# Attention layer in rounds: one head pair's projections between the scores of the pair ahead

### What is the reference?

```python
proj = h @ w_in                       # q, k, v of 3 groups, and z (1024 columns)
for g, (window, dilation) in enumerate(((128, 1), (512, 4), (2048, 16))):
    q = rms_norm(qkv[:, :, g, 0], q_norm[g])
    k = rms_norm(qkv[:, :, g, 1], k_norm[g])
    o, lse = dilated_window_group(q, k, v, window, dilation, slopes)   # ALiBi, causal
wts = softmax(stack(lses), axis=0)    # the groups merged by their denominators
o = sum(wts[..., None] * stack(outs), axis=0)
y = (o * silu(z)) @ w_out
```

### Which lines change?

Layer 1 now runs in 9 rounds of 36 slots. In each slot of round r TensorE makes one q, k or v pass of pair r and after it one or two score packs of pair r-1, with the product by v two packs later; round 0 has projections alone and round 8 attention alone. For that q, k and v of two pairs are held at once, the packs of a head are ordered so that one accumulator bank is finished at a time (two banks, and 16 pack buffers instead of 4), and the sum of squares of one slot is taken in the middle of the next slot's pass. The z projections of all pairs are made before the rounds and silu(z) is written to the place of the gated result. To make room, x is stored to DRAM before the rounds and read back for the end. VectorE scales and gates the numerators in place and masks packs of equal blocks in one instruction. The output weights are loaded and scaled during round 8.

The core of the diff; in functions that are rewritten only the new lines are shown:

```diff
-PACKS = [(g, p) for g in range(3) for p in packs_of(g)]
+PACKS = [(0, p) for p in packs_of(0)]
+for _r in range(4):
+    PACKS += [(1, p) for p in packs_of(1)[2 * _r:2 * _r + 2]] + [(2, packs_of(2)[_r])]
 NPK = len(PACKS)
...
+    UNITS += [("v", _g, 0, 0), ("qk", _g, 0, 0), ("qk", _g, 0, 1), ("v", _g, 0, 1), ("qk", _g, 0, 2), ("qk", _g, 0, 3),
+              ("v", _g, 0, 2), ("qk", _g, 1, 0), ("v", _g, 0, 3), ("qk", _g, 1, 1), ("qk", _g, 1, 2), ("qk", _g, 1, 3)]
+NU = len(UNITS)
+QK_ORDER = [u for u in UNITS if u[0] == "qk"]
+V_ORDER = [u for u in UNITS if u[0] == "v"]
+VT_AT = {12 * _g + p: [4 * _g + b for b in bs] for _g in range(3) for p, bs in ((9, (0,)), (10, (1, 2)), (11, (3,)))}
+PV_LAG = 2
+NSLOT0, NSLOT1 = 10, 6
+def packs_at(it, u):
+    if it == 0:
+        return range(0)
+    n = 2 * NPK
+    return range(n * (it - 1) + u * n // NU, n * (it - 1) + (u + 1) * n // NU)
+def passes_behind(p):
+    p -= PV_LAG
+    if p < 0 or p % NPK < NP0 or (p % NPK - NP0) % 3 != 2:
+        return []
+    return [4 * (p // NPK) + (p % NPK - NP0) // 3]
...
         pe_norm_t(e, 1, 1, xn1)
         pe_out0(e, 3)
         pe_norm_t(e, 1, 2, xn1)
+        pe_z1(e, 0)
         pe_norm_t(e, 1, 3, xn1)
+        for t4 in range(1, 4):
+            pe_z1(e, t4)
+    def pe_z1(e, t4):
...
+        e.wait_ge(s_hTa, 16 + 8 * (t4 + 1))
+        for hp in range(8):
+            n = 8 * t4 + hp
+            if n >= 4:
+                e.wait_ge(s_z1, n - 3)
+            for dc in range(8):
+                w = zall[:, dc, hp * 128:(hp + 1) * 128] if hp < 6 else zall2[:, dc, (hp - 6) * 128:(hp - 5) * 128]
+                r = e.matmul(banks[2 + n % 4][:, :], lhsT=w, rhs=hT[:, dc, t4 * 512:(t4 + 1) * 512], start=(dc == 0),
+                             stop=(dc == 7))
+            r.then_inc(s_zp, 1)
+    def act_z1(e, t4):
+        e.wait_ge(s_o0, 8 * (t4 + 1))
+        for hp in range(8):
+            n = 8 * t4 + hp
+            e.wait_ge(s_zp, n + 1)
+            e.activation(out=uT[:, hp, t4 * 512:(t4 + 1) * 512], in_=banks[2 + n % 4][:, :], func=AF.Silu).then_inc(s_z1, 1)
...
+        for tt in range(NT):
+            e.wait_ge(s_x1, 2 * (tt + 1))
+            e.dma_start(out=x1_d[tt], in_=xs[:, tt, :]).then_inc(d_xst, 16)
...
+    def pe_unit(e, s):
+        hp, (kind, g, j, t) = unit_at(s)
...
+            e.wait_ge(s_z1, 32)
+        if s >= 3:
+            if qk_at(s - 3) is not None:
+                e.wait_ge(s_qk, qk_at(s - 3) + 1)
...
+                e.wait_ge(s_vcp, v_at(s - 3) + 1)
+        if s % 12 == 0:
+            e.wait_ge(d_w1[g], 16 * (hp + 1))
+        c0 = 256 if kind == "v" else 128 * j
+        for dc in range(8):
+            if dc == 4:
+                pe_norm(e, s - 1)
+            o, h = banks[bank][:, :], hT[:, dc, t * 512:(t + 1) * 512]
+            if g < 2:
+                o, h = blocked(o, g), h.rearrange("p (a k i) -> p a k i", a=4, i=(8, 32)[g])
+            r = e.matmul(o, lhsT=gsl[g][:, dc, c0:c0 + 128], rhs=h, start=(dc == 0), stop=(dc == 7))
+        r.then_inc(s_proj, 1)
...
+    def pe_norm(e, s):
+        n = qk_at(s)
...
+        e.wait_ge(s_sq, n + 1)
...
+    def pe_ring(e, r):
+        if r < 2:
+            e.wait_ge(s_z1, 32)
+        elif RING_ALL[r - 2][0] == "sc":
+            e.wait_ge(s_exp, RING_ALL[r - 2][1] + 1)
+        else:
+            e.wait_ge(s_vst, RING_ALL[r - 2][1] + 1)
...
+    def pe_pv(e, a):
+        head, r4 = a // 4, a % 4
+        hp, h = head // 2, head % 2
+        acc = banks[6 + a % 2]
+        if a >= 2:
+            e.wait_ge(s_num, a - 1)
+        else:
+            e.wait_ge(s_x1, 32)
+        if a % 8 == 0:
+            e.wait_ge(s_vst, 12 * (hp + 1))
+            e.wait_ge(s_von, 6)
+        e.wait_ge(s_msk, NPK * head + NP0 + 3 * r4 + 3)
+        first = True
+        for i in list(range(NP0)) + [NP0 + 3 * r4 + k for k in range(3)]:
+            g, pack = PACKS[i]
+            for kb, ncol, off in pack:
+                pt = PT[slot_of(NPK * head + i)[0]][:, off:off + ncol]
+                nb = ncol // 128
+                if g == 0:
+                    o = acc[:, :].rearrange("p (a k i) -> p k a i", a=4, i=8)[:, kb:kb + nb, :, :]
+                    m = pt.rearrange("p (k r a i) -> p r k a i", k=nb, r=4, a=4)[:, r4, :, :, :]
+                elif g == 1:
...
+    def pe_layer1(e):
+        for s in range(NSLOTS):
+            if unit_at(s):
+                pe_unit(e, s)
+            else:
+                pe_norm(e, s - 1)
+            for p in packs_in(s):
+                pe_scores(e, p)
+                for a in passes_behind(p):
+                    pe_pv(e, a)
+            for v in vts_in(s):
+                pe_vt(e, v)
+        for a in passes_in(NSLOTS):
+            pe_pv(e, a)
...
+    def act_rstd(e, s):
+        n = qk_at(s)
+        if n is None:
+            return
         e.wait_ge(s_nrm, n + 1)
+        if n >= 3:
+            e.wait_ge(s_qk, n - 2)
+        e.activation(out=sdt[n % 3][:, :], in_=banks[3][:, :], func=AF.Ln, scale=1.0 / 64,
                      bias=epsb[:, 0:1]).then_inc(s_ln, 1)
         e.wait_ge(s_ln, n + 1)
...
+    def act_layer1(e):
+        e.wait_ge(d_xst, 16 * NT)
+        for s in range(NSLOTS + 2):
+            for p in packs_in(s - 1):
+                act_exp(e, p)
+            for a in passes_in(s - 1):
+                act_den(e, a)
+            act_rstd(e, s - 1)
+            act_square(e, s)
...
+    def dve_mask(e, p):
+        hp, h = p // (2 * NPK), p // NPK % 2
+        g, pack = PACKS[p % NPK]
+        if p % (2 * NPK) == 0:
+            e.wait_ge(d_em[hp % 2], 16 * (hp // 2 + 1))
+        e.wait_ge(s_exp, p + 1)
+        em = Em[hp % 2][:, h * 3 + g, :]
+        pt = PT[slot_of(p)[0]]
+        widths = [ncol for kb, ncol, off in pack]
+        if len(set(widths)) == 1:
+            n, w = len(widths), widths[0]
+            a = pt[:, 0:n * w].rearrange("p (n w) -> p n w", n=n)
+            r = e.tensor_tensor(out=a, in0=a, in1=em[:, 0:w].unsqueeze(1).broadcast_to([128, n, w]), op=ALU.mult)
...
+    def dve_num(e, a):
+        hp, nlo, cs = a // 8, 64 * (a // 4 % 2), slice(a % 4 * 512, (a % 4 + 1) * 512)
+        r = rd[a % 2][nlo:nlo + 64, :]
+        e.wait_ge(s_rd, a + 1)
+        e.tensor_tensor(out=r, in0=banks[6 + a % 2][nlo:nlo + 64, :], in1=r, op=ALU.mult).then_inc(s_num, 1)
+        e.wait_ge(s_num, a + 1)
+        e.tensor_tensor(out=uT[nlo:nlo + 64, hp, cs], in0=r, in1=uT[nlo:nlo + 64, hp, cs],
+                        op=ALU.mult).then_inc(s_uT, 1)
...
+        for s in range(NSLOTS + 4):
+            dve_v(e, s - 1)
+            for v in vts_in(s - 1):
+                dve_vst(e, v)
+            for p in packs_in(s - 1):
+                dve_mask(e, p)
+            dve_qk(e, s - 1)
+            for a in passes_in(s - 3):
+                dve_num(e, a)
+            if s in WOG_AT:
+                wog1_mul(e, 2 * WOG_AT.index(s), s_wog1)
...
     def wog1_mul(e, kc, done):
+        e.wait_ge(s_pv, 56)
         e.wait_ge(d_wo1[kc], 16)
         e.tensor_tensor(out=wog1[:, kc, :], in0=stg1[kc][:, :], in1=gate_rep[:, 1, :], op=ALU.mult).then_inc(done, 1)
...
     def sp_out1(e):
-        after_layer1(e)
-        for kc in range(8):
-            e.dma_start(out=stg1[kc][:, :], in_=wo1_d[kc * 128:(kc + 1) * 128, :]).then_inc(d_wo1[kc], 16)
+        e.wait_ge(s_sc1, 280)
+        for kc in range(6):
+            e.dma_start(out=stg1[kc], in_=wo1_d[kc * 128:(kc + 1) * 128, :]).then_inc(d_wo1[kc], 16)
+        e.wait_ge(s_proj, NU * 8)
+        for kc in range(6, 8):
+            e.dma_start(out=stg1[kc], in_=wo1_d[kc * 128:(kc + 1) * 128, :]).then_inc(d_wo1[kc], 16)
+        e.wait_ge(d_xst, 16 * NT)
+        for tt in range(NT):
+            if tt >= 10:
+                kc = tt - 10
+                e.wait_ge((s_wog1, s_wog1p)[kc % 2], kc // 2 + 1)
+            e.dma_start(out=xo[tt], in_=x1_d[tt]).then_inc(d_xr[tt], 16)
         for tt in range(NT):
             e.wait_ge(s_x2, 2 * (tt + 1))
-            e.dma_start(out=y_t[tt], in_=xs[:, tt, :]).then_inc(d_y, 16)
+            e.dma_start(out=y_t[tt], in_=xo[tt]).then_inc(d_y, 16)
         e.wait_ge(d_y, 16 * NT)
```

More of the change, by code:

```diff
@@ L73, in blocked @@
     return bank.rearrange("p (k a i) -> p a k i", k=4, a=4, i=32)
-ITEMS = []
+UNITS = []
 for _g in range(3):
[L79 to L86, removed]
+    UNITS += [("v", _g, 0, 0), ("qk", _g, 0, 0), ("qk", _g, 0, 1), ("v", _g, 0, 1), ("qk", _g, 0, 2), ("qk", _g, 0, 3),
[16 more added lines that the diff above has]
+    return [4 * (p // NPK) + (p % NPK - NP0) // 3]
+RING_SC, RING_VT, RING_ALL = {}, {}, []
+for _it in range(9):
+    for _u in range(NU):
+        for _p in packs_at(_it, _u):
+            RING_SC[_p] = len(RING_ALL)
+            RING_ALL.append(("sc", _p))
+        if _it < 8:
+            for _b in VT_AT.get(_u, ()):
+                RING_VT[12 * _it + _b] = len(RING_ALL)
+                RING_ALL.append(("vt", 12 * _it + _b))
 def build():
@@ L169, in build @@
```

(245 more changed lines are left out.)

230 lines of the change are left out of this document (40 added, 190 removed).

### What did one profiled run look like?

How to read it: one execution, slowest core, us unless ns; L and a number is a source line. 1 busy time by engine, 2 the same in 40 slices (tenths; PEclk the granted TensorE clock), 3 DMA queues, 4 the chain that set the end, 5 groups by cost and what they waited for, 6 DMA issues and landing times.

```text
span 1725.1 us, 23990 instructions; the slowest of 8 cores (1712.7 to 1725.1 us)
## 1 busy us (share of the span) xinstructions
PE 1329.9 (77%) x7584; PEld 673.2 (39%) x7584; DVE 677.4 (39%) x1656; ACT 809.4 (47%) x1339; POOL 158.3 (9%) x151
## 2 busy tenths in 40 slices
PE   1335999883444599799799799799889889889749
PEld 0122454431122244444444444444444544534514
DVE  1030254312433143544544534534534544543543
ACT  3040111343444466565565565565665665565500
POOL 2011000015233200000000000000000000000020
PEclk9656999996767798599599599599599599599569
DMA  9838577533000022012011111111210210210033
GB/s 211 158 52 122 96 163 156 134 50 82 0 1 0 12 35 37 8 28 31 13 28 26 19 28 21 23 28 12 33 28 6 39 28 3 42 19 1 1 139 154
DMA packets 101832, 89.29 MB, mean 52 GB/s; under 512 B 51792, under 2 KB 85840, under 8 KB 101712
## 3 DMA queue, kind: packets, MB, share of 16 engines
q0 software_dynamic: 58608, 44.67, 18.5%
q1 hardware_dynamic: 43104, 43.10, 8.2%
HBM read 115.65 MB, written 16.78 MB: 77 GB/s over the span
## 4 chain that ended last, share of the span: by engine, by line
PE 66%; DMA 9%; DVE 8%; ACT 7%; issue 6%; POOL 2%; POOLq 0%; DVEq 0%; ACTq 0%; SPq 0%
PE bank L966 31%; PE bank L1015 7%; PE bank L989 7%; DMA arena<-ada_w 6%; PE bank L526 5%; PE bank L1213 3%; PE bank L705 3%; DVE arena L1158 3%; PE bank L973 3%; PE bank L555 2%; DMA arena<-w 2%; ACT arena L1063 1%; ACT arena L374 1%; DMA arena<-wo 1%; DVE arena L1134 1%
## 5 line engine op out<-in xcount | busy, mean ns | idle before, releaser
L966 PE MATMUL bank<-hT,arena 128*128 128x512 bf16 x2560 | 609.6, 388 | 1.4 <-ACT hT L417 1.4
L966 PEld LDWEIGHTS bank<-hT,arena 128*128 128x128 bf16 x2560 | 254.1, 100 | 310.4 <-issue 28.8
L1147 DVE TENSOR_TENSOR arena<-arena 128x256 bf16<-128x256 bf16 (+1 forms) x768 | 151.0, 258 | 194.1 <-ACT arena L1063 193.2
L1063 ACT ACTIVATE arena<-bank 128x512 bf16<-128x512 f32 x320 | 164.7, 570 | 124.7 <-PE bank L989 124.2
L1015 PE MATMUL bank<-arena 128*128 128x64 bf16 (+3 forms) x1536 | 154.8, 268 | 77.9 <-DVE arena L1158 53.7
L1089 ACT ACTIVATE arena<-bank 128x512 bf16<-128x512 f32 x192 | 113.9, 597 | 176.9 <-PE bank L966 152.3
L1122 DVE SCALAR_TENSOR_TENSOR arena<-bank,gq,arena 128x512 bf16<-128x512 f32 x96 | 72.1, 751 | 216.9 <-ACT arena L1053 216.9
L1015 PEld LDWEIGHTS bank<-arena 128*128 128x128 bf16 x1536 | 103.1, 126 | 134.5 <-issue 126.6
L989 PE MATMUL bank<-arena 64*128 64x256 bf16 (+1 forms) x768 | 143.0, 347 | 0.0
L1050 ACT ACTIVATE arena<-bank,epsb 128x512 f32<-128x512 f32 x192 | 131.4, 684 | 9.1 <-PE bank L973 9.1
L1053 ACT ACTIVATE arena<-arena 128x512 f32<-128x512 f32 x192 | 121.3, 632 | 17.9 <-ACT arena L1050 0.4
(11 more groups left out here) (95 smaller groups left out, 1142.0 us busy)
## 6 DMA issues: line engine op xcount, KB each, us to landing
arena<-w POOLq DMA_DIRECT2D x24, 768.0 KB, 9.1
arena<-ada_w POOLq DMA_DIRECT2D x6, 2048.0 KB, 31.7
xs<-x SPq DMA_DIRECT2D x16, 512.0 KB, 26.0
arena<-wo SPq DMA_DIRECT2D x16, 512.0 KB, 4.9
y<-xs SPq DMA_DIRECT2D x16, 512.0 KB, 2.6
arena<-w POOLq DMA_DIRECT2D x8, 512.0 KB, 8.5
arena<-w POOLq DMA_DIRECT2D x16, 256.0 KB, 5.8
u_bounce<-arena SPq DMA_DIRECT2D x8, 512.0 KB, 3.3
```

What stands on the lines that cost most here:

```text
L966: r = e.matmul(o, lhsT=w[:, dc, c0:c0 + 128], rhs=h, start=(dc == 0), stop=(dc == 7))
L1063: e.activation(out=PT[p % 4][:, 0:tot], in_=banks[4 + p % 4][:, 0:tot], func=AF.Exp).then_inc(s_exp, 1)
L1147: r = e.tensor_tensor(out=pt, in0=pt, in1=Em[hp % 2][:, h * 3 + g, 0:ncol], op=ALU.mult)
```

### How fast was the old version?

| what | before |
|---|---|
| time, median of 3 runs (1722.54 to 1789.19) | 1724.41 us |
| profiled execution: its time / span of its slowest core | 1726.65 us / 1725.1 us |
| spans of the 8 cores | 1712.7 to 1725.1 us |
| mean granted TensorE clock, share of full | 0.815 to 0.820 |
| PE busy | 1329.9 us (77%) |
| ACT (ScalarE) busy | 809.4 us (47%) |
| DVE (VectorE) busy | 677.4 us (39%) |
| POOL (GpSimd) busy | 158.3 us (9%) |
| chain that ended last: PE / DMA / DVE / ACT | 66% / 9% / 8% / 7% |

### What was predicted before the run?

It took TensorE to bound the attention layer. Layer 1: z 48, round 0 78, seven rounds 672, last round 44: 842, from 596 to 1438 us; gap 2 and output 60 made 1500. Forecast 1495 us, 1445 to 1570.

### What happened to the run time?

Run time went down by 8.7%.

The changed kernel took 1576.84 us (median of 4 runs, 1569.08 to 1642.18) against 1724.2 us before: a ratio of 0.9133, 95% interval 0.9064 to 0.9202. The profiled execution took 1571.01 us, its slowest core 1569.0 us.

A forecast was written before the change was run, and what follows sets the result against it.

The forecast's parts named there:

- Full clock in the mixed rounds: Layer 1, attention between projection passes: TensorE stays busy at full clock; attention's 35 us of half-clock work cost about 18.
- The way to the other side: Mixed rounds: attention's matmuls pull the clock down throughout; a round about 185 us, kernel about 2130; chance of slower 0.04.
- The z passes ahead: Layer 1, before the rounds: the z passes of all pairs, 32 matmuls a pair, take 48 us.
- the gap ahead of the output projection: After layer 1: the gap of 26 us falls to some 2, since the output weights come earlier.
- the output projection: End of the kernel: 57 us of output and the last store remain, 60 us.
- A mixed round: Layer 1, seven rounds of projections with attention: 96 us each, 672 in all.
- 93 us of TensorE: TensorE's work in a mixed round: 75 + 18 = 93 us.
- 3 us for ScalarE's chain: Added to a mixed round for ScalarE's square, sum, root and scale, in order through three banks; ScalarE 75 us busy.
- The last round: End of layer 1: attention alone at half clock, 44 us.
- The first round: Layer 1, round 0, after the z passes: 78 us.

### Why was the prediction right in direction and too low in time?

**The main cause.** The kernel became 9% faster because TensorE no longer does a pair's projections and a pair's attention one after the other. With that mixing alone undone, and everything else of the change kept, the kernel took 1785.16 us, against 1571.01 us with it (profiled execution) and about 1725 us before. In a mixed round (the projections of one pair with the attention of the pair ahead) TensorE is busy for 96 of 102.7 us at full clock; apart, the same work took 81 us of projections at full clock and 52 us of attention at 0.55, of which it was idle for 16. So of the 30.7 us that mixing saves in a pair about half (14.8) is work done at the faster clock and about half (15.9) idle time filled.

**Full clock in the mixed rounds: right.** The granted clock is 1.00 in six of the seven mixed rounds and 0.98 in the seventh. The way to the other side that the prediction named, that attention's matmuls would pull the clock down throughout and give 2130 us, did not happen. It held a true part: in the old kernel, scores over 128 rows instead of 64, with the same columns, raised the clock of the attention stage from 0.57 to 0.86. But the whole kernel then took 1666.95 us: the faster clock and the changes of rows that went with it gave 58 us of 1725 together, and the stage waited longer for VectorE's masks (5.9 us in a stage, 3.1 before). Mixing gives TensorE projections to do in those waits as well.

**The sizes that failed.** The forecast was 1495 us, 1445 to 1570, from a sum of 1500 us; the span was 1569.0 us, and the median of 1576.84 us lies above the range's end. The z passes ahead (48 us forecast, 46 taken), the gap ahead of the output projection, closed by loading and scaling the output weights early (2 forecast, 3.5 taken), and the output projection were right. Three terms were not:

- A mixed round: 96 us forecast, 102.7 taken, 47 us in seven rounds. The step that failed is the sum of 93 us of TensorE and 3 us for ScalarE's chain; TensorE was busy for 96 us and idle for 6.7. The sum gave changes between 128-row passes and 64-row scores no price. Each cost about 98 ns, 7.2 us a round; with scores over 128 rows the round fell to 97.7 us and the kernel to 1531.68 us. TensorE was then busy for 89 us of a round, so that the forecast's 93 had, by chance, room for about half of that cost. And the sum overlooked a wait of the new order: two groups of v transposes in one slot share a ring of two banks with the scores, so the second waits for that slot's exponential, 3.8 us a round; with them spread the round fell to 99.1 us and the kernel to 1545.84 us. Both edits gave 95.1 us a round, about the 96 of the forecast, and 1514.13 us.
- The last round: 44 us forecast, from the old attention stage; 57.3 us taken from its first scores. Some 8 us of this is the new order itself: with the mixing undone an attention stage took 52 us. There the products with v mostly follow each other every 4.92 us, through denominator, exponential and mask on two engines that work in order. The other 5 us go, as the traces read, to the early output weights, whose scaling the sum put at nothing: while GpSimd scaled them, masks on VectorE took up to 2.57 us in place of 0.42, and the first head's first product came 16.4 us after the first scores, in place of 11.8. More score banks changed nothing (1571.07 us with five instead of two). Both readings come from the traces; no run took the loop apart or moved the scaling.
- The first round: 78 us forecast, 85.5 taken up to the first scores, with 5.7 us of waits for ScalarE's squares.

**What was not expected at all.** Without the mixing, the rest of the change costs 60 us against the old kernel (1785 to 1725): a pair apart took 133.4 us without its z passes, the old one 130.2 with them, and the z passes come on top. The new kernel has three projection banks for six and two score banks for four, and apart, scores waited 98.5 us for exponentials in the whole kernel and the sums of squares 43.8 us for ScalarE. That the smaller rings cause this is argued from these waits; no run gave the banks back to all stages. In the mixed rounds the waits of the scores for exponentials are gone and those of the sums are 2.6 us.

### What carries over to other kernels?

When one stage is bound by a chain through several engines and another by TensorE alone, put the second into the first's waits: here it was worth 214 us, while a faster clock in the waiting stage, with its row changes gone, gave 58. Then count what alternates: the number of changes between matmuls of different row counts times the 0.1 us measured here, and the buffers that two kinds of work now share. Price a stage left alone at the end by its loop through the engines and by the work that was moved into it, not by what it took in the old order.

### What did the runs show of the hardware?

- A change between matmuls of 128 and of 64 rows cost 98 ns (518 changes, 50.7 us): the weights of the first matmul of the other kind were loaded only when the one before was through (1143.19 us, its columns ending at 1143.09), while among matmuls of 128 rows they were loaded during it. The Trainium skill, "TensorEngine Tiling (Array Packing)", Key Properties, says that changing the tiling mode drains TensorE. The trace agrees, with these 98 ns a change.
- The score matmuls over 64 rows or over 128, at equal columns, gave the old kernel's attention stage another granted clock: 0.57 with 64 rows, 0.86 with 128, though TensorE was busy for less of the stage in the second case (24 us of 37, against 35 of 44). In the mixed rounds 64-row scores stood between projections at a clock of 1.00.
- Masks on VectorE that began while GpSimd multiplied the output weights took 1.05 to 2.57 us, and ended 0.3 us after GpSimd's instruction; the 236 masks outside these multiplications took at most 0.43 us.
